# Two blocks of a transformer on one core: in the second block's feed-forwards the RMS root is applied to the gate sums, and the key/value stage gets two modulation loads and shared copies

**Profile.** How to read it: one execution, slowest core, us unless ns; L and a number is a source line. 1 busy time by engine, 2 the same in 40 slices (tenths; PEclk the granted TensorE clock), 3 DMA queues, 4 the chain that set the end, 5 groups by cost and what they waited for, 6 DMA issues and landing times.

```text
span 2339.2 us, 44768 instructions
## 1 busy us (share of the span) xinstructions
PE 2284.6 (98%) x16568; PEld 2030.1 (87%) x16568; DVE 1751.9 (75%) x2788; ACT 1275.5 (55%) x1943; POOL 31.4 (1%) x71
## 2 busy tenths in 40 slices
PE   7999999999999999999999999999999999999998
PEld 7888988888888868888889998988888899989887
DVE  7898888987988877767667685766666676857666
ACT  5445464454445665446446573654464466646444
POOL 0000000000000000000000000000000000000000
PEclk9999999999999999999999999999999999999999
DMA  9897869877988316654555441455555553415553
GB/s 344 285 347 248 307 206 318 320 247 289 323 316 286 118 55 211 229 197 164 188 191 180 144 164 46 163 197 188 189 175 191 190 173 134 165 40 187 194 188 122
DMA packets 131445, 480.66 MB, mean 205 GB/s; under 512 B 14720, under 2 KB 14896, under 8 KB 130912
## 3 DMA queue, kind: packets, MB, share of 16 engines
q1 hardware_dynamic: 128448, 467.62, 58.2%
q0 software_dynamic: 2848, 10.93, 1.4%
HBM read 477.41 MB, written 1.07 MB: 205 GB/s over the span
## 4 chain that ended last, share of the span: by engine, by line
PE 87%; DVE 5%; ACT 4%; issue 3%; DMA 1%; DVEq 0%; POOL 0%; ACTq 0%; SPq 0%; POOLq 0%
PE bank L627 85%; ACT work L1490 1%; DMA ring<-weights 1%; ACT w_hi L1490 1%; PE bank L656 1%; DVE w_lo L2173 1%; DVE y L2207 1%; ACT h_split L1490 1%; DVE y L2374 1%; PE bank L1293 0%; DVE x L2379 0%; DVE work L2618 0%; ACT y L1490 0%; PE bank L925 0%; DVE x L2479 0%
## 5 line engine op out<-in xcount | busy, mean ns | idle before, releaser
L627 PE MATMUL bank<-h_split,w_hi 128*128 128x256 f32 (+1 forms) x5344 | 1139.3, 333 | 12.2 <-DVE h_split L2262 3.4
L2173 DVE TENSOR_TENSOR w_lo<-ring,w_hi 128x1024 fp32r<-128x1024 f32 x715 | 870.9, 1222 | 322.8 <-ACT w_hi L1490 321.1
L1490 ACT ACTIVATE w_hi<-ring 128x1024 fp32r<-128x1024 f32 x726 | 766.5, 1058 | 606.4 <-PE bank L627 500.1
L627 PEld LDWEIGHTS bank<-h_split,w_hi 128*128 128x128 f32 x5344 | 893.4, 189 | 103.4 <-issue 8.1
L627 PE MATMUL bank<-h_split,w_lo 128*128 128x256 f32 x3896 | 743.7, 282 | 0.5 <-DVE w_lo L2173 0.5
L627 PEld LDWEIGHTS bank<-h_split,w_lo 128*128 128x128 f32 x3896 | 608.4, 190 | 24.7 <-DVE w_lo L2173 0.9
L1490 ACT ACTIVATE work<-bank 128x512 f32<-128x512 f32 (+1 forms) x266 | 154.8, 587 | 320.8 <-PE bank L627 290.2
L627 PE MATMUL bank<-w_hi,act_hi 128*128 128x512 f32 x704 | 275.4, 391 | 0.3 <-DVE act_lo L2284 0.2
L627 PE MATMUL bank<-w_lo,act_hi 128*128 128x512 f32 x704 | 274.9, 390 | 0.0
L627 PE MATMUL bank<-w_hi,act_lo 128*128 128x512 f32 x704 | 273.9, 389 | 0.0
L2207 DVE CUSTOM_DVE_ANT_0 y<-ring,v_first 128x1024 f32<-128x1024 f32 x160 | 189.3, 1219 | 2.7 <-DMA ring<-weights 2.6
(11 more groups left out here) (230 smaller groups left out, 1561.4 us busy)
## 6 DMA issues: line engine op xcount, KB each, us to landing
ring<-weights SPq DMA_DIRECT2D x886, 512.0 KB, 4.9
work<-cmp POOLq DMA_DIRECT2D x8, 512.0 KB, 7.2
sq<-rows POOLq DMA_DIRECT2D x6, 512.0 KB, 6.5
work<-lora POOLq DMA_DIRECT2D x2, 1024.0 KB, 5.9
x<-x_in SPq DMA_DIRECT2D x1, 1024.0 KB, 6.0
out<-y SPq DMA_DIRECT2D x2, 512.0 KB, 2.6
const_sb<-consts POOLq DMA_DIRECT2D x1, 726.0 KB, 9.6
v_first<-c_in SPq DMA_DIRECT2D x1, 512.0 KB, 4.0
```

Of the source, the lines that this page charges most:

```text
L627: return nc.tensor.matmul(out, lhsT, rhs, start=start, stop=stop, skip_group_check=skip)
L1490: return nc.scalar.activation(out, in_, f, bias=bias, scale=scale, **kw)
L2173: tt(w_lo[q % SLOTS][:, :], ring[n % RING][:, c * HALF:(c + 1) * HALF], w_hi[q % SLOTS][:, :].bitcast(F32), ALU.subtract).then_inc(halves_ ...
```

**Starting point.**

| what | value |
|---|---|
| median of 3 runs | 2342.88 us (2342.38 to 2346.92) |
| the profiled execution | 2341.05 us, its span 2339.2 us |
| PE busy | 2284.6 us, 98% of the span, 16568 matmuls |
| DVE busy | 1751.9 us, 75% |
| ACT busy | 1275.5 us, 55% |
| DMA | 480.66 MB, mean 205 GB/s |
| granted clock of PE over the span | 1.00 |

**Reference program.**

```
def rms_norm(x, g):
    return x * lax.rsqrt(jnp.mean(x * x, axis=-1, keepdims=True) + 1e-6) * g

# first block, per layer: feed-forward, mixer, feed-forward, each
h = rms_norm(x, g_pre) * (1.0 + scale) + shift      # modulate_pre: scale, shift = silu(c) @ ada_w + ada_b
y = swiglu_ffn(h, w_in, w_out)                      # or the short convolution, or attention
x = x + weight * gate * rms_norm(y, g_post)
# ahead of the attention layer, once: kv = modulate_pre(x, ...) @ kv_w     (1024 -> 3 branches x 2 x 4 groups x 64)

# second block, per layer
h = h + 0.5 * _swiglu(_rmsnorm(h, ffn1_norm), ffn1_w_in, ffn1_w_out)
h = h + mixers(_rmsnorm(h, mix_norm))
h = h + 0.5 * _swiglu(_rmsnorm(h, ffn2_norm), ffn2_w_in, ffn2_w_out)

def _swiglu(x, w_in, w_out):                        # w_in 1024 x 5632, w_out 2816 x 1024
    gate, up = jnp.split(x @ w_in, 2, axis=-1)
    return (jax.nn.silu(gate) * up) @ w_out
```

**Patch.** Three things, independent of each other:

- **Second block's feed-forwards.** The `norm` ahead of each of the four (`deferred`) transposes x itself, not x divided by its root. The splits of x (times the gain) and the first matmuls therefore no longer stand behind the root. ACT makes the first square, then all splits, then the other three squares and the roots. PE spreads the roots over a row per token (`spread_roots`, two matmuls behind the first half of the second pair), DVE copies that row once (`root_row`) and multiplies every gate sum by it ahead of the silu (`rooted`, and in `sum_sides`); the up half stays undivided, and `half_add` multiplies by half the root where it multiplied by 0.5. The filler matmuls stay only behind a `post`. The first tile leaves the low weights of its second half to the end (`late_first_tile`).
- **Modulation loads.** The key/value stage has riders behind tiles 3 and 6 where it had them behind 5, 6, 7 and 8; the feed-forwards (0, 2) and (1, 0) around it carry 21 each where they had 20.
- **Key/value copies.** The four `kz` copies and the first of the values go from DVE to ACT; `wide` goes half by half, both token groups of a half together; in `again` DVE makes its chunks 1 and 3 with no copy or weight half between them.

The core of the diff:

```diff
-FFN_RIDERS = {..., (0, 2): spaced(20, FFN_TILES), (1, 0): spaced(20, FFN_TILES), (1, 2): [4, 8, 12, 16]}
+FFN_RIDERS = {..., (0, 2): spaced(21, FFN_TILES), (1, 0): spaced(21, FFN_TILES), (1, 2): [4, 8, 12, 16]}
-            add("kv", riders=[5, 6, 7, 8])
+            add("kv", riders=[3, 6])
@@ PE
+            def late_turn(st):
...
+                if st.x_from == "post":
+                    keep_clock(SPARE, KEEP_BEFORE["post"])
+                pe.wait_ge(front_taken, st.front)
+                pe.wait_ge(x_ready, st.update - 4 + 2)
+                for j in (0, 1, 3):
+                    turned_part(j, 0)
+                pe.wait_ge(x_ready, st.update - 4 + 3)
+                for j, t in ((0, 1), (1, 1), (2, 0), (2, 1), (3, 1), (4, 0), (5, 0), (6, 0), (7, 0)):
+                    turned_part(j, t)
+                pe.wait_ge(x_ready, st.update)
+                for j in range(4, KC):
+                    turned_part(j, 1)
+            def late_first_tile(st, q, f):
...
+                for k in range(KC):
+                    high(k)
+                    for i in range(2):
+                        w, o = (q + i) % SLOTS, half(FRONT[f % 2], i)
+                        mm(o, whi3[w][:, k, :], hi3[:, k, :], k == 0 and i == 0, False, True)
+                        if i == 0:
+                            mm(o, wlo3[w][:, k, :], hi3[:, k, :], False, False, True)
+                    if k:
+                        low_part(k - 1)
+                low_part(KC - 1)
+                half_wait(q + 1)
+                for k in range(KC):
+                    ins = mm(half(FRONT[f % 2], 1), wlo3[(q + 1) % SLOTS][:, k, :], hi3[:, k, :], False, k == KC - 1, True)
+                ins.then_inc(half_used, 2)
+            def spread_roots(st):
+                pe.wait_ge(root_ready, 2 * PLAN[PLAN.index(st) - 1].norm + 2)
+                for t in range(2):
+                    ins = mm(half(3, 0)[:, t * P:(t + 1) * P], rs[:, t:t + 1].to_broadcast([P, P]), K("ident"), True, True)
+                ins.then_inc(roots_spread, 1)
@@ PE, kv
-                wide(st, 8, 0, (0, 1))
-                wide(st, 8, 1, (0, 1))
-                wide(st, 8, 0, (2, 3)).then_inc(*kv_pe.step("values_0"))
-                wide(st, 8, 1, (2, 3))
+                for i in range(4):
+                    for c in range(2):
+                        ins = wide(st, 8, c, (i,))
...
@@ ACT
+            def late_norm(st):
...
+                square(st, 0, piece(x, 0))
+                parts_of_h(st)
+                advance(st.half + 2)
+                for p in range(1, 4):
+                    ready(p)
+                    square(st, p, piece(x, p))
+                for t in range(2):
+                    root(st, t)
+                def gate_late(hh, turn=0):
+                    a = silu_at(hh)
+                    act.wait_ge(gate_rooted, turn * 2 + (HALVES * st.late + hh + 1))
+                    fn(silu_t[:, a], silu_t[:, a] if hh in (0, HALVES - 1) else summed[:, hh % 2, 0], ACT.Silu).then_inc(silu_ready, 1)
                 elif st.kind == "kv":
+                    for t in range(4):
+                        f, br, g = st.front + 4 + t, t // 2, 2 * (t % 2)
+                        advance(st.half + 2 * (4 + t) + 3)
+                        act.wait_ge(half_used, st.half + 2 * (4 + t) + 2)
+                        act.wait_ge(front_taken, f)
+                        fn(kz[:, br, g:g + 2, :], pair(FRONT[f % 2]), ACT.Copy).then_inc(front_taken, 1)
@@ DVE
+            def late_norm(st):
...
+                for j in range(KC):
...
+                    if j in (3, 7):
+                        lo_part(st.half + 1, j // 4)
+                advance(st.half + 2)
+                for t in range(2):
+                    inverse(st, t)
+                dve.wait_ge(root_ready, 2 * st.norm + 2)
+                ts_(half_root, rs, 0.5, None, ALU.mult).then_inc(half_rooted, 1)
@@ DVE, sum_sides
                     tt(summed[:, hh % 2], corr[:, hh % 2], both_banks(hh)[:, :, 0], ALU.add).then_inc(sides_summed, 1)
+                    if st.rooted:
+                        dve.wait_ge(sides_summed, turn * 2 + (st.apart + hh))
+                        tt(summed[:, hh % 2, 0], summed[:, hh % 2, 0], root_row, ALU.mult).then_inc(gate_rooted, 1)
+                def rooted(hh, j, b):
+                    dve.wait_ge(half_used, q + j + 1)
+                    if hh == 0:
+                        dve.wait_ge(roots_spread, st.late + 1)
+                        cp(root_row, half(3, 0)).then_inc(root_row_ready, 1)
+                        dve.wait_ge(root_row_ready, st.late + 1)
+                    tt(silu_t[:, silu_at(hh)], half(b, 0), root_row, ALU.mult).then_inc(gate_rooted, 1)
@@ DVE, half_add
-                    stt(out=piece(x, p), in0=bank[p][:, :], scalar=0.5, in1=piece(x, p), op0=ALU.mult, op1=ALU.add
+                    stt(out=piece(x, p), in0=bank[p][:, :], scalar=half_root[:, p // 2:p // 2 + 1], in1=piece(x, p), op0=ALU.mult, op1=ALU.add
```

More of the change, by code:

```diff
@@ L99, in __init__ @@
         self.post, self.update, self.ffn, self.branch = at["post"], at["update"], at["ffn"], at["branch"]
-        self.scaled, self.apart = at["scaled"], at["apart"]
+        self.scaled, self.apart, self.xs, self.late = at["scaled"], at["apart"], at["xs"], at["late"]
+        self.deferred = kind == "norm" and mod is None and gain.startswith("ffn")
+        self.rooted = False
 class Counter:
@@ L133 @@
 OPEN = 8
-FFN_RIDERS = {(0, 0): list(range(OPEN - 1)) + [OPEN + i for i in spaced(16, FFN_TILES - OPEN)], (0, 2): spaced(20, FFN_TILES), (1, 0): spaced(20, FFN_TILES), (1, 2): [4, 8, 12, 16]}
+FFN_RIDERS = {(0, 0): list(range(OPEN - 1)) + [OPEN + i for i in spaced(16, FFN_TILES - OPEN)], (0, 2): spaced(21, FFN_TILES), (1, 0): spaced(21, FFN_TILES), (1, 2): [4, 8, 12, 16]}
 def make_plan():
-    at = dict(tile=0, half=0, turn=0, sums=0, front=0, norm=0, pre=0, post=0, update=0, ffn=0, branch=0, scaled=0, apart=0)
+    at = dict(tile=0, half=0, turn=0, sums=0, front=0, norm=0, pre=0, post=0, update=0, ffn=0, branch=0, scaled=0, apart=0, xs=0, late=0)
     plan = []
@@ L158, in add @@
             at[k] += m
+        if st.deferred:
+            at["xs"] -= 1
+        st.rooted = len(plan) > 1 and plan[-2].deferred
+        if st.rooted:
+            at["late"] += 1
         if kind == "ffn":
@@ L430, in chunk @@
         def chunk(st, j):
+            if st.deferred and j == 3:
+                return half(FRONT[(st.front + 1) % 2], 0)
             if j < 4:
@@ new lines, in late_first_tile, with low_part @@
+            def late_first_tile(st, q, f):
+                high, full = wait_hi(st), wait_h(st)
+                hi3, lo3 = h_of(st.kind)
+                half_wait(q)
+                pe.wait_ge(hi_ready, q + 2)
+                def low_part(k):
+                    full(k)
+                    for i in range(2):
+                        mm(half(FRONT[f % 2], i), whi3[(q + i) % SLOTS][:, k, :], lo3[:, k, :], False, False, True)
+                for k in range(KC):
+                    high(k)
+                    for i in range(2):
+                        w, o = (q + i) % SLOTS, half(FRONT[f % 2], i)
[9 more added lines that the diff above has]
+                ins.then_inc(half_used, 2)
@@ L757, in gate_up_apart @@
                     ins.then_inc(half_used, 1)
+                    if i == 0 and between:
+                        between(st)
             def down(st, q, hh, turn=0):
@@ L1541, in x_wait @@
                 return wait
+            def late_norm(st):
+                ready = x_wait(st)
+                open_run()
+                advance(st.half + 1)
+                ready(0)
+                square(st, 0, piece(x, 0))
[6 more added lines that the diff above has]
+                    root(st, t)
             def norm(st):
+                if st.deferred:
+                    late_norm(st)
+                    return
                 open_run()
@@ L1595, in opened_gates, with first_values @@
                 advance(q + 3 * OPEN + 2)
+            def first_values(st):
+                act.wait_ge(*kv_pe.at("values_0"))
+                fn(vz.rearrange("p (b c g) d -> p c b (g d)", b=2, c=2)[:, 0], pair(FRONT[(st.front - 2) % 2]), ACT.Copy
+                   ).then_inc(front_taken, 1)
             def again(st):
@@ L2574, in again @@
                 low(3)
+                advance(st.half)
                 advance(st.half + 1)
@@ L2581, in again @@
                 low(7)
[L2582 removed]
+                last_values(st)
             def compressed():
```

75 lines of the change are left out of this document (52 added, 23 removed).

**After the run.** The kernel now needs 0.54% less time.

| what | before | after |
|---|---|---|
| median (4 runs each, taken together) | 2344.9 us (2342.38 to 2347.04) | 2331.55 us (2330.31 to 2333.49) |
| ratio after to before | | 0.9946, 95% interval 0.9935 to 0.9958 |
| profiled execution, its span | 2341.05, 2339.2 us | 2330.31, 2328.5 us |

The kernel is 0.54% faster, 10 to 15 us by the interval. 2331.0 was predicted. The spans differ by 10.7 us, where the sum gave 11.7.

What follows compares the result with a forecast made beforehand. PE was taken to bound the kernel (87% of the chain that ended last). Key/value 6.3, riders -0.3 and norms 5.7 summed to 11.7 us; forecast median 2331.0 us, own range 2328.5 to 2333, with rivals 2328 to 2336.5.

Steps and rivals of the forecast that it cites:

- Key/value, 6.3 us: End of the key/value stage: three PE waits and a low clock behind them go, 6.3 us; bounds 0 and 6.3.
- The three waits: PE, end of key/value: 1.07 us for low weights (DMA), 1.48 for a PSUM bank, 2.36 ahead of the next feed-forward.
- The 0.3 us to spare: Ahead of feed-forward (1, 0): with `wide` in quarters the next weights are ready before PE needs them, by 0.3 us.
- The clock's 1.4 us: Behind the 2.36 us wait: 14 matmuls ran at 1.2 GHz; without a long wait the clock stays up, 1.4 us.
- Rider feed-forwards, -0.3: Feed-forwards (0, 2) and (1, 0): extra modulation passes and a later-finished group cost 0.3 us for both, between 0 and 2.
- Norms, gross 6.2, net 5.7: Second block's four norms: earlier first matmuls less spreading, 6.2 us; less small waits and `half_add`, 5.7; bounds 0 and 7.
- the signs named for being right: Profile: no PE wait over 0.5 us from 540 to 570, clock 1.0, the first-tile times, unwaited spreading, no idle PE in loops.
- Roots, 1.0 us of room: Deferred norms: roots are there at 1707.6, PE comes to spreading them at 1708.6, one microsecond to spare.
- The rival of the late roots: Deferred norms: PE waits at spreading or first gate sum, or VectorE starts the loop behind; 5 us less, 2336; chance 0.13.
- The loop's product, cost 0: Feed-forward loops: 20 products of 0.43 us on VectorE per feed-forward cost 0, covered by 2.6 us of room.
- The rival on the slower side: Loop: the product holds PE; 0.3 us per pass cancels all gains, 0.6 gives 2355; chance 0.03.
- A lower clock behind bare transposes: Feed-forward starts without fillers: the clock falls behind transposes, three times 1.4 us, 2335; chance 0.05.

Runs made afterwards that it cites:

- riders alone: Kernel before with only the modulation loads moved (key/value riders at 3 and 6, 21 in each neighbour); ratio 0.9986 to the kernel before.
- squares first: Changed kernel with ScalarE's three later squares put back ahead of the splits in the four deferred norms; ratio 0.9962 to the kernel before.
- 36 transposes in a row: Changed kernel with 20 transposes of a constant ahead of x's 16, where fillers had stood, behind half and resid; ratio 0.9968 to the kernel before.
- norms alone: Kernel before with only the second block's deferred norms, key/value stage and riders as before; median 2338.33 us, ratio 0.9975.
- before without fillers: Kernel before, norms undivided as they were, without fillers in the three feed-forwards behind half and resid; median 2344.91 against 2343.25 us, ratio 1.0006.
- three extra products: Changed kernel with three extra gate products on VectorE, into unused rows, per gate sum in the loops; ratio 0.9945 to the kernel before.
- `wide` in halves: Changed kernel with key/value's wide matmuls in halves of the contraction as before, all else changed; 2331.06 us, ratio 0.9949 to the kernel before.
- six extra products: Changed kernel with six extra gate products on VectorE per gate sum, seven in place of one; ratio 0.9988 to the kernel before.
- fillers back: Changed kernel with 20 filler records put back ahead of the transposes of the three feed-forwards behind half and resid; median 2337.03 us, ratio 0.9973.

**Why the prediction held, step by step.**

- **Key/value, 6.3 us: 6.24.** The three waits went by the cures named: the first by the riders, the third by the copies' order and the quarters (1.4 us of it are the quarters alone), the second by either. The 0.3 us to spare were not there: PE waits 0.28 us, until VectorE's low part is ready. The clock's 1.4 us came too, as no long pause is left; but I had taken a drop behind such a pause as certain, and with the riders alone a pause of 2.37 us was left and the clock stayed.
- **Rider feed-forwards, -0.3: no cost to be seen.** In (1, 0) the waits that went (4.91 - 0.28 = 4.63 us) and the clock's 1.4 make 6.0 of the stage's 6.24 us, so no cost shows; (0, 2) took 180.33 us from its norm's wait (320.04 before, 320.98 after) to its update (500.37, 501.31) with 20 riders and with 21: VectorE's idle time took the passes in. So 0.3 us were taken off that nobody paid.
- **Norms, gross 6.2, net 5.7: 7.04.** The mechanism held, the size of its first term was off. For the three behind `half` and `resid` 2.3 us was taken as won at the start, and it is 6.12 - 3.51 = 2.61. I let the first matmul begin when the last transpose's record ends; it begins one pitch (the distance of two starts) behind its start, 1.7 us behind the first transpose instead of 2.0. Given back are 0.64, not 0.5 and some: 0.13 in the first tile, 0.37 for the spreading, where 0.48 was taken, 0.1 in the matmuls behind it. The `post` norm gave 1.13 for 0.8, by the same error: its first matmul comes 5.69 us behind the last `down` (1058.39 to 1064.08), where 6.17 was worked out. The 7.04 lie a hair over the upper bound of 7, and of the signs named for being right one failed for this reason: the first tile was to begin 1.9 to 2.1 us behind the last `down` and 6.1 in the first; it was 1.67 to 1.74, and 5.69.
- **Roots, 1.0 us of room: 1.6** (1699.3 to 1700.94), and the first gate sum's bank made nobody wait. The rival of the late roots did not come, and the run with squares first shows why the order was needed and what it was worth.
- **The loop's product, cost 0: 0.** The rival on the slower side wanted a price of 0.3 us per pass. Three more products cost 0.1 us per feed-forward, six more 1.9, and that at its ends: the 2.6 us of lead counted in the step were not used up inside the loop even then.
- **`half_add`:** 2.73 us for four pieces, the first at 0.18 us behind PE's bank: no cost, 0.1 to 0.2 was taken.
- **Sum.** 6.24 + 7.04 = 13.3 us by stages for 11.7; the runs say 10 to 15. The profiled execution shows 10.7, as its mixers and its start were 2.5 us slow by chance. That the median hit 2331.0 to half a microsecond is partly luck: two medians of four runs each, in a kernel whose runs spread over 3 to 5 us. Two errors cancel in it: by stages the gain is 1.6 us larger than the sum, and the median of the kernel before, 2342.88 when the forecast was made, came out at 2344.9.
- **A lower clock behind bare transposes:** it did not come, nor did it behind 36 transposes in a row.

**What to carry to other kernels.**

Fillers that hold a clock are free only while something else is late. Once the late thing is moved (here the root, past the matmuls, since it scales rows that a linear map leaves apart) they are the path, and that is where its 2 us per norm were: the early x alone gave nothing until the fillers went. A wait at the end of a stage can be a chain of several; try each cure alone, since two may serve the same wait or the same drop of the clock, and then their gains don't add.

When runs scatter by more than the effect, compare distances between marks of the same code. Feed-forwards of 187.50 and 185.53 us repeated to 0.02 us in kernels whose spans differ by 5.

**What the runs showed of the hardware.**

- **Behind a pause of 2 us the clock may fall or stay.** Leaving out the start of the program, pauses of PE of 2.04 to 2.40 us stand eleven times in the fourteen traces. The granted clock fell to 0.50 (1.2 GHz) behind eight: 570.03 (before), 574.41 and 2046.90 (norms alone), 570.63, 1515.68 and 2150.31 (before without fillers), 2036.48 (three extra products), 2038.43 (squares first). It stayed at 1.00 (2.4 GHz) behind 1704.64 (before without fillers), 569.27 (riders alone) and 2038.96 (`wide` in halves). Where the pause is the same 2.07 us in front of the same instructions, both occur. Of the pauses of 1.67 to 1.89 us that stand alone two have a drop behind them (1.76 at 2064.04 with `wide` in halves, 1.70 at 2064.48 with six extra products), and five don't, the longest 1.89 us (1407.58, fillers back). Of two that stand 5 us apart (1.77 and 1.80 us, norms alone) the second has one. A drop cost a feed-forward 1.46 us. What else decides is open.
- **fp32 transposes seem to hold the clock:** 3.8 us of them, three times, without a drop.
- **The second block's second mixer scatters:** 257.23 to 262.55 us for the same code in 14 executions, where the feed-forwards' spread is 0.03. It goes with PE's waits of over 0.3 us in it, which sum to 4.1 us in the shortest and 7.5 in the longest. In the four longest (261.08 to 262.55) the clock also fell once; it did so in one short one too (258.24). Why the waits differ is open.
